# The mixer's output projection as a 2x2 block product with seven products, its difference operands formed in place

**Trace summary.** One profiled execution on the slowest core, in us unless ns is written; L12 is line 12 of the kernel. 1 busy time (PEld: TensorE's weight loads), 2 busy tenths in 40 slices (PEclk: granted clock), 3 DMA queues, 4 the chain that ended last, 5 costly groups with the idle time before them and its releaser, 6 DMA issues.

```text
span 2391.0 us, 33033 instructions
## 1 busy us (share of the span) xinstructions
PE 2318.7 (97%) x12306; PEld 1881.6 (79%) x12306; DVE 1582.6 (66%) x2066; ACT 889.7 (37%) x1383; POOL 1166.3 (49%) x699
## 2 busy tenths in 40 slices
PE   7999999999999998999999999999999999999996
PEld 5787777778888786778878777888777888788885
DVE  6657878876611648435776676656787666876788
ACT  4455464442200324553423323222363333434344
POOL 4355667663443535445233333334465545566664
PEclk9999999999999999999999999999999999999997
DMA  5323333337111353333122222222135444844221
GB/s 214 132 103 113 130 125 108 128 126 262 44 44 53 116 138 118 132 119 129 57 67 70 85 73 66 81 95 70 62 124 181 145 150 154 337 187 169 96 106 71
DMA packets 130087, 285.73 MB, mean 120 GB/s; under 512 B 13601, under 2 KB 49441, under 8 KB 125362
## 3 DMA queue, kind: packets, MB, share of 16 engines
q1 hardware_dynamic: 96672, 230.61, 27.5%
q10 hardware_dynamic: 33298, 53.56, 6.9%
HBM read 205.43 MB, written 78.72 MB: 119 GB/s over the span
## 4 chain that ended last, share of the span: by engine, by line
PE 45%; DVE 8%; issue 3%; DMA 2%; ACT 2%; POOL 1%; DVEq 0%; SPq 0%; ACTq 0%
PE pt L3744 15%; PE pt L3215 11%; PE wk L3744 6%; PE wk L3571 4%; PE pt L3571 3%; DMA eb<-o_d 1%; PE wk L3755 1%; PE wk L3656 1%; DVE darg L2750 1%; PE pt L3231 1%; DVE eb L2832 1%; PE wk L3694 1%; PE wk L3690 1%; PE wk L3689 1%; DVE ea L2834 0%
## 5 line engine op out<-in xcount | busy, mean ns | idle before, releaser
L834 POOL TENSOR_TENSOR w_hi<-w_raw,ones 128x1024 fp32r<-128x1024 f32 x70 | 136.8, 1954 | 542.0 <-PE pt L3215 503.3
L838 POOL TENSOR_TENSOR w_lo<-w_raw,w_hi 128x1024 fp32r<-128x1024 f32 x80 | 217.3, 2716 | 86.7 <-ACT w_hi L1110 65.5
L896 POOL TENSOR_TENSOR xl<-sraw,xh 128x512 fp32r<-128x512 f32 x80 | 137.6, 1730 | 81.0 <-ACT xh L1180 79.7
L979 POOL TENSOR_TENSOR wr_l<-raw,wr_h 128x512 fp32r<-128x512 f32 x80 | 137.0, 1718 | 81.2 <-ACT wr_h L1802 81.2
L3215 PE MATMUL pt<-h,w_hi 128*128 128x512 f32 x512 | 168.1, 409 | 0.0
L3215 PE MATMUL pt<-l,w_hi 128*128 128x512 f32 x512 | 158.5, 391 | 0.0
L3215 PE MATMUL pt<-h,w_lo 128*128 128x512 f32 x512 | 158.2, 390 | 0.0
L949 POOL TENSOR_TENSOR l<-kq,h 128x512 fp32r<-128x512 f32 x64 | 89.2, 1404 | 102.5 <-ACT h L1484 102.5
L979 POOL TENSOR_TENSOR wr_l<-fraw,wr_h 128x512 fp32r<-128x512 f32 x60 | 80.1, 1339 | 91.4 <-ACT wr_h L1802 91.4
L3215 PE MATMUL pt<-xh,w_hi 128*128 128x512 f32 x384 | 119.5, 393 | 0.6 <-ACT ea L1366 0.6
L3215 PE MATMUL pt<-xh,w_lo 128*128 128x512 f32 x384 | 118.7, 390 | 0.0
(11 more groups left out here) (669 smaller groups left out, 6726.1 us busy)
## 6 DMA issues: line engine op xcount, KB each, us to landing
w_raw<-ws_d SPq DMA_DIRECT2D x82, 512.0 KB, 3.4
fx_d<-stg SPq DMA_DIRECT2D x106, 256.0 KB, 2.8
sraw<-ws_d SPq DMA_DIRECT2D x32, 512.0 KB, 5.8
fraw<-ws_d SPq DMA_DIRECT2D x32, 512.0 KB, 5.0
raw<-ws_d SPq DMA_DIRECT2D x32, 512.0 KB, 8.6
kq<-ws_d SPq DMA_DIRECT2D x14, 1024.0 KB, 5.5
xs0f<-fx_d SPq DMA_DIRECT2D x10, 1024.0 KB, 4.9
xs1f<-fx_d SPq DMA_DIRECT2D x9, 1024.0 KB, 4.8
```

Source lines behind the costliest of these rows:

```text
L834: nc.gpsimd.tensor_tensor(out=w_hi[:, u, :], in0=w_raw[:, u, :], in1=zeros, op=ALU.add).then_inc(w_hi_done, 1)
L838: nc.gpsimd.tensor_tensor(out=w_lo[:, u, :], in0=w_raw[:, u, :], in1=w_hi[:, u, :].bitcast(f32), op=ALU.subtract).then_inc(w_split, 1)
L896: nc.gpsimd.tensor_tensor(out=lo, in0=sc_factor(n, SC_ORDER[i]), in1=hi.bitcast(f32), op=ALU.subtract).then_inc(sw_lo, 1)
L979: nc.gpsimd.tensor_tensor(out=low, in0=src, in1=high.bitcast(f32), op=ALU.subtract).then_inc(wl_done, 1)
```

**Timings so far.**

| what | value |
|---|---|
| time, median of 3 executions | 2393.75 us (2391.98 to 2397.63) |
| time of the profiled execution | 2392.79 us |
| its span, first to last instruction | 2391.0 us |
| TensorE matmuls busy | 2318.7 us, 97% of the span, 12306 matmuls |
| VectorE busy | 1582.6 us, 66% |
| ScalarE busy | 889.7 us, 37% |
| GpSimd busy | 1166.3 us, 49% |
| mean granted TensorE clock | 0.989 of full speed |

**Computes.**

```python
y_ssd = rmsnorm(yz, ssd_norm.reshape(SSD_GROUPS, -1)).reshape(bsz, length, D_MIX_SSD)   # scan result
v = causal_dwconv(sc_c * sc_h, sc_conv_w)
y_sc = sc_b * v * jax.nn.silu(z_sc)                                                      # branch
mix = jnp.concatenate([y_ssd, y_sc], axis=-1) @ w_out
x = x + rmsnorm(mix, norm_post)
gate = jax.nn.sigmoid(x @ w_ple_gate)
return x + gate * (p_i @ w_ple_proj)
```

**Modification.** The projection is written as C = A B in 2x2 blocks, where a block of the activations is the branch or the scan result in one half of the positions, and a block of the weights is half of `w_out` by rows and by columns. Seven products of differences and sums of blocks take the place of eight; each product has 4 tiles of 24 matmuls, 28 tiles and 672 matmuls in all. The differences of the activation blocks are formed by VectorE, in place of operands that are used up, and split again by ScalarE (high) and by VectorE or GpSimd (low). The sums of weight tiles are formed by VectorE from raw tiles that are loaded again; ScalarE makes the high part of every weight tile in place of GpSimd, which keeps the low part. Finished banks are copied out by ScalarE and added by VectorE to the blocks of the result; squares and their sums go by half tiles of 128x512.

```diff
+O_ORDER = (1, 2, 6, 7, 4, 5, 3)
+O_TILES = 4 * len(O_ORDER)
...
+    def o_operand(p, k):
+        a, b = cols(0), cols(1)
+        return {1: (sh[:, k, a], sh[:, k, b]), 2: (yh[:, k, a], yh[:, k, b]), 6: (sh[:, k, a], sh[:, k, b]),
+                7: (xl[:, k, a], sl[:, k, b]), 4: (yh[:, k, a], yl[:, k, a]), 5: (sh[:, k, a], sl[:, k, a]),
+                3: (yh[:, k, b], yl[:, k, b])}[p]
...
+            tile = O_FIRST + 2 * q + {1: 0, 2: 1, 6: 0, 7: 0, 4: 9, 5: 9, 3: 1}[O_ORDER[i]]
+            sp.dma_start(o_raw(g), halves(ws[tile, :, :])).then_inc(o_raw_in[g % 2], 16)
...
+        def o_rest(g):
+            hi, lo = o_slot(g)
+            pool.wait_ge(o_hi, O_HI + g + 1)
+            nc.gpsimd.tensor_tensor(out=lo, in0=o_factor(g), in1=hi.bitcast(f32), op=ALU.subtract).then_inc(o_lo, 1)
...
+        branch_copy(6)
+        o_high(0)
+        branch_high(6)
+        o_high(1)
+        branch_copy(7)
+        o_high(2)
+        branch_high(7)
+        for k in range(KT):
+            second_input(k)
...
-            TT(out=sl[:, i, :], in0=vbuf[:, i, :], in1=sh[:, i, :].bitcast(f32), op=ALU.subtract).then_inc(lo_done, 1)
+            TT(out=sh[:, i, cols(1)], in0=vbuf[:, i, cols(0)], in1=sh[:, i, cols(0)].bitcast(f32), op=ALU.subtract).then_inc(lo_done, 1)
...
+        def operand_sum(name, k):
+            count = O_SUMS.index((name, k))
+            a, b = cols(0), cols(1)
+            if name == "T1":
+                dve.wait_ge(lo_done, KT + k + 1)
+                ins = TT(out=vbuf[:, k, a], in0=vbuf[:, k, b], in1=vbuf[:, k, a], op=ALU.subtract)
+            elif name == "T3":
+                dve.wait_ge(val_done, KT + k + 1)
+                dve.wait_ge(o_t, O_T + count)
+                ins = TT(out=vbuf[:, k, b], in0=xbc[:, k, b], in1=vbuf[:, k, b], op=ALU.subtract)
+            elif name == "T2":
+                if k < 4:
+                    dve.wait_ge(mm_done, S_OUT)
+                else:
+                    dve.wait_ge(o_prod, O_PROD + 4)
+                dve.wait_ge(o_t, O_T + O_SUMS.index(("T1", k)) + 1)
+                ins = TT(out=o_second(k), in0=xbc[:, k, b], in1=vbuf[:, k, a], op=ALU.subtract)
+            else:
+                dve.wait_ge(lo_done, 2 * KT + k + 1)
+                dve.wait_ge(o_t, O_T + count)
+                ins = TT(out=xbc[:, k, a], in0=xbc[:, k, a], in1=o_second(k), op=ALU.subtract)
+            ins.then_inc(o_t, 1)
...
+        def weight_sum(g):
+            i, q = divmod(g, 4)
+            hi, lo = o_slot_raw(g)
+            raw = o_raw(g)
+            dve.wait_ge(o_raw_in[g % 2], O_RAW_IN + 16 * (g // 2 + 1))
+            dve.wait_ge(o_ext_in[q], O_EXT_IN[q] + {6: 32, 7: 48, 5: 64, 3: 80}[O_ORDER[i]])
+            if O_ORDER[i] == 6:
+                link(TT(out=hi, in0=hi, in1=lo, op=ALU.add))
+                ins = TT(out=raw, in0=hi, in1=raw, op=ALU.subtract)
+            elif O_ORDER[i] == 7:
+                ins = TT(out=raw, in0=raw, in1=lo, op=ALU.subtract)
+            elif O_ORDER[i] == 5:
+                ins = TT(out=o_kept(q), in0=o_kept(q), in1=raw, op=ALU.add)
+            else:
+                link(TT(out=raw, in0=raw, in1=lo, op=ALU.add))
+                dve.wait_ge(o_wsum, O_WSUM + o_sums_before(20 + q) + 1)
+                ins = TT(out=raw, in0=raw, in1=o_kept(q), op=ALU.subtract)
+            ins.then_inc(o_wsum, 1)
...
+            out = o_block(name, q)
+            TT(out=out, in0=out, in1=wk[:, q, :], op=ALU.add).then_inc(o_add, 1)
...
+        for k in range(6):
+            operand_sum("T1", k)
+            operand_sum("T3", k)
...
         branch(7)
-        for i in range(KT):
-            dve.wait_ge(hi_done, 2 * KT + i + 1)
-            TT(out=yl[:, i, :], in0=xbc[:, i, :], in1=yh[:, i, :].bitcast(f32), op=ALU.subtract).then_inc(lo_done, 1)
...
+        for k in range(KT):
+            second_input_low(k)
+        for k in range(6, KT):
+            operand_sum("T1", k)
+            operand_sum("T3", k)
+        for k in range(4):
+            operand_sum("T2", k)
+            operand_sum("T4", k)
+        for k in range(4, KT):
+            operand_sum("T2", k)
+            operand_sum("T4", k)
+            operand_low("T2", k - 4)
+        block_sum("C11", 0)
+        weight_sum(8)
+        for k in range(4, KT):
+            operand_low("T2", k)
+        weight_sum(9)
+        block_sum("C11", 1)
+        block_sum("C11", 2)
+        weight_sum(10)
+        block_sum("C11", 3)
+        for k in range(4):
+            operand_low("T4", k)
+        weight_sum(11)
+        for k in range(4, KT):
+            operand_low("T4", k)
+        for g in range(12, 16):
+            weight_sum(g)
...
+        half_scale(0, 4, bank(0))
+        block_sum("C22", 0)
+        weight_sum(24)
+        for q in range(3):
             residual(q)
-        last_squares(1)
+        block_sum("C22", 1)
+        weight_sum(25)
+        for q in range(3, 6):
+            residual(q)
+        block_sum("C22", 2)
+        weight_sum(26)
+        for q in range(6, KT):
+            residual(q)
+        square_sum(8)
+        block_sum("C22", 3)
+        weight_sum(27)
...
-        def mixer(j, u):
-            project(j * 4 + (S_OUT + 2 * u), j * 2 + (N_OUT + u - 1), 0, u, (sh, sl), (lo_done, KT), last=False)
-            project(j * 4 + (S_OUT + 2 * u + 1), None, 1, u, (yh, yl), (lo_done, 2 * KT), first=False)
...
+        def mixer_tile(g, between=None):
+            i, q = divmod(g, 4)
+            p = O_ORDER[i]
+            out = wk[:, q, :] if p in (2, 5, 3) else bank(q)
+            pe.wait_ge(o_lo, O_LO + g + 1)
+            pe.wait_ge(*{1: (evac_done, N_SB + 7 + q // 2), 2: (lo_done, 2 * KT + 1), 6: (o_copy, O_COPY + q + 1), 7: (o_copy, O_COPY + 4 + q + 1),
+                         4: (o_copy, O_COPY + 8 + q + 1), 5: (o_add, O_ADD + q + 1), 3: (o_add, O_ADD + 4 + q + 1)}[p])
+            w = o_slot(g)
+            for k in range(KT):
+                if q == 0:
+                    pe.wait_ge(*{1: (lo_done, KT + k + 1), 2: (lo_done, 2 * KT + k + 1), 6: (o_ld, O_LD + k + 1), 7: (o_lp, O_LP + k + 1),
+                                 4: (o_ld, O_LD + KT + k + 1), 5: (o_ld, O_LD + 2 * KT + k + 1), 3: (o_lp, O_LP + KT + k + 1)}[p])
+                x = o_operand(p, k)
+                at_ = slice(k % 4 * P, (k % 4 + 1) * P)
+                for n, (wt, xx) in enumerate(((w[0], x[0]), (w[0], x[1]), (w[1], x[0]))):
+                    ins = MM(out, wt[:, k // 4, at_], xx, start=p in (1, 2, 5) and k == 0 and n == 0, stop=k == KT - 1 and n == 2,
+                             skip_group_check=True)
+                if k == KT - 1:
+                    ins.then_inc(o_prod, 1)
```

More of the change, by code:

```diff
@@ L66 @@
 S_OUT, N_OUT = 20, 26
[L67 to L71, removed]
+S_GATE, N_GATE = 20, 26
+S_G, N_G = 28, 34
+S_U, N_U = 52, 58
+S_OUT2, N_OUT2 = 60, 66
+S_FF, N_FF = 68, 74
+O_FIRST = S_OUT + 4 * C
+O_SKIPPED = 4 * C + 2 * KT
+O_ORDER = (1, 2, 6, 7, 4, 5, 3)
+O_TILES = 4 * len(O_ORDER)
+O_SUMS = [(n, k) for n2 in (("T1", "T3"), ("T2", "T4")) for k in range(KT) for n in n2]
+O_HIGH = [(n, k) for n in ("T3", "T2", "T4", "B22", "T1") for k in range(KT)]
+O_LOW_DVE = [(n, k) for n in ("T2", "T4", "T1") for k in range(KT)]
+O_LOW_POOL = [(n, k) for n in ("T3", "B22") for k in range(KT)]
 B_MATRICES = 3
-B_TILE0 = (S_G + 4 * C + 2 * KT, S_G + 4 * C + KT, S_G + 4 * C)
-B_SKIPPED = 4 * C + B_MATRICES * KT
+B_TILE0 = (S_G + O_SKIPPED + 2 * KT, S_G + O_SKIPPED + KT, S_G + O_SKIPPED)
+B_SKIPPED = O_SKIPPED + B_MATRICES * KT
 B_ORDER = (1, 2, 6, 7, 5, 4, 3)
@@ L113 @@
 LN_READY = 1
+O_RAW_IN, O_EXT_IN = 64, (1 + len(LEVELS), 1, 1, 2)
+O_HI, O_LO, O_WSUM, O_PROD = C, C, 2 * C, 3 * C
+O_COPY, O_ADD, O_SQ, O_ACC = KT, 2 * C, C, C
+O_T, O_TH, O_LD, O_LP = C, KT, 64, 64
 class Chain:
@@ L404, in evacuated, with halves, o_slot, o_slot_raw @@
             eng.wait_ge(k_dve, K_DVE + k_dve_count(e, q))
+    def halves(ap):
+        return ap.rearrange("p (a n) -> p a n", a=2)
+    def o_slot(g):
+        if g in (0, 4, 8, 12, 16, 20, 24):
+            return halves(w_hi[:, 0, :]), halves(w_lo[:, 0, :])
+        if g % 4 == 2:
+            return halves(w_hi[:, 1, :]), halves(w_lo[:, 1, :])
+        if g in (1, 5, 9, 13):
+            return halves(os_b[0][:]), halves(os_b[1][:])
+        if g in (3, 7, 11):
+            return xl[:, 4:6, cols(1)], xl[:, 6:8, cols(1)]
+        r = 0 if g % 4 == 3 else 4
+        return sh[:, r:r + 2, cols(1)], sh[:, r + 2:r + 4, cols(1)]
+    def o_slot_raw(g):
+        if g % 2 == 0:
+            return halves(os_w[0][:, g // 2 % 2, :]), halves(os_w[1][:, g // 2 % 2, :])
+        if g in (1, 5, 9, 13):
+            return halves(acc_a[:]), halves(acc_b[:])
+        if g in (3, 7, 11):
+            return mm[:, 4:6, cols(1)], mm[:, 6:8, cols(1)]
+        r = 0 if g % 4 == 3 else 4
+        return os_s[:, r:r + 2, cols(1)], os_s[:, r + 2:r + 4, cols(1)]
+    def o_raw(g):
+        return halves(w_raw[:, g % 2, :])
+    def o_kept(q):
```

(282 more changed lines are left out.)

124 lines of the change are left out of this document (95 added, 29 removed).

**Estimate beforehand.** The prediction took TensorE to bound the output projection, with VectorE becoming as busy after the change. 21 us won less about 17 lost made it 4 to 5 us faster: 2389 us, range 2376 to 2405 us.

**Effect.** The kernel now needs 2.3% more time.

The changed kernel takes 2450.72 us (median of 4 executions, 2447.07 to 2451.78) against 2395.21 us for the kernel before in the same session: a ratio of 1.023, interval 1.0212 to 1.0248, slower by 55.5 us. The forecast was 2389 us.

A forecast was written before the change was run, and what follows sets the result against it.

The forecast's parts named there:

- 96 matmuls fewer save 21 us: Output projection: 96 of 768 matmuls go at an unchanged price each, winning 21 us on the path that sets the end.
- 17 us of waits: Output projection: TensorE's expected losses at the start, in the third and fourth products and in the last, about 17 us together.
- VectorE gets 108 operations on half tiles and 24 sums on whole ones: Output projection, about 150 us long: added VectorE work of 117 to 168 us makes it as busy as TensorE.
- twelve sums ahead of the branch's last group: Projection's start: difference sums delay that group to near 638 us, the first product wants it near 629.6; 8 to 9 us lost.
- In the third and fourth product 5 us are lost: There, weight sums and operand splits come from VectorE and GpSimd at about TensorE's pace; 5 us lost.
- In the last product 4 us are lost: Projection's last product: weight sums stand between residuals, so TensorE waits; 4 us lost.
- The hand-over to the gate: After the projection: matmuls fill only 17.43 of 20 us there, and this stays as it was.
- The way to slower: VectorE and GpSimd block each other throughout, some 30 us of waits, about 2403 us; slower by over 0.2%: chance 0.27.
- The forecast's 0.82 us: Output projection: price of one VectorE operation on 128x512, a half; a whole was priced at 1.2 to 3.3 us.

**Why the prediction was wrong.**

The forecast was 2389 us, 4 to 5 us faster, and the kernel became 55.5 us slower. The main cause: the order of loads in SyncE's queue. The extra raw tiles that a weight sum needs stood behind a load that waits until GpSimd has finished an earlier weight, so weights came one at a time, 12.3 to 13.1 us apart in the third product and 9.6 to 11.5 in the fourth, where TensorE uses one up in 5.5. With nothing changed but the order of loads (the extra tiles ahead of that load, the residual's tiles ahead too) the kernel took 2405.4 us, 12.6 us above the kernel before in place of 55.5: 43 of the 55 us.

Point by point:

- *96 matmuls fewer save 21 us at the same price each.* The number was right, the price was not. Before, the granted clock was 1.00 over the whole stage; after, it was 0.81 over the third and fourth product, with matmuls starting 0.42 us apart after a wait and 0.23 later. Of the 232.5 us that the stage now took, some 154 are the matmuls at the old pace, 53 are waits, and 23 came from slower matmuls, more than the saving. With all loads in order the stage took 184.9 us: 154 for the matmuls, 22 of waits, 7 of slower matmuls. The forecast had no term for the clock, though it expected 17 us of waits.
- *VectorE gets 108 operations on half tiles and 24 sums on whole ones, 117 to 168 us, and is as busy as TensorE.* The amount lay in the range, partly by luck: 146 us in all, with 106 operations on halves dearer than forecast (1.11 us in the mean, not 0.82) and 24 sums on wholes near the cheap end (1.29 us). But the stage lasted 232.5 us, and only over the first two products was VectorE nearly full (49 of 51 us).
- *At the start, twelve sums ahead of the branch's last group cost 8 to 9 us.* TensorE waited 7.25 us there, a little under the forecast. (The forecast's sum does not come out as written: 631.7 and 12 x 0.7 make 640.1 us and not 638. Measured was 636.9: VectorE left the normalisation at 624.0, and the group's own two operations took 1.22 and 0.69 us in place of 1.96 and 2.22.) But it is not a loss of its own: with the group put first the kernel took 2450.0 us, no less, since the wait returned, as 3.5 us in the second product and before the third (4.8 became 11.4 us). What costs is that VectorE has some 46 to 54 us of work almost without a pause between the first matmul and the first weight sum; TensorE has 43 for the first two products.
- *In the third and fourth product 5 us are lost, because weight sums and operand splits come at about TensorE's pace.* This is the step that failed. It counted the work of VectorE and GpSimd and not the path of one weight: load, sum, high part, low part, and then the next load. TensorE waited 30.1 us there while VectorE was busy 31 of 82 us and stood idle 4 to 10 us before a sum, for a tile that was loading. With the extra loads put ahead, and nothing else changed but where the residual's loads stand, the 30.1 us became 7.8.
- *In the last product 4 us are lost, because weight sums stand between residuals.* It was 15.3 us, by the same queue: an extra tile went out at 817.84, behind a raw load that had waited for GpSimd until 815.57, and VectorE stood idle 7.62 us for it. With all loads in order 4.4 us remained, which is what the forecast had for the engines' part.
- *The hand-over to the gate stays as it was.* That held: TensorE is busy 17.46 of the first 20 us of the gate's projection, against 17.43 before.
- *The way to slower: VectorE and GpSimd hold each other up, about 2403 us.* The slowdown of single operations is real (a sum of half a tile took up to 2.9 us beside GpSimd and 0.69 alone), but the whole sums, which this way priced at nearly 3 us, took 1.29 in the mean. With the two engines kept apart at the start and the loads left as they were, the kernel still took 2443.1 us. So that way to slower was there, but small, and its 2403 us was 9 us above the kernel before where 55 came.

The forecast therefore judged the engines' waits about rightly in sum: with all loads in order 22 us of waits remained where it had 17, and the kernel lands at 2405.4 us, just past the edge of its range of 2376 to 2405. It left out the load queue, whose order the change had rewritten. The rows before could not show it as a limit, for there DMA was busy 0.17 of the time; the program's order of loads could.

What stays open: with all loads in order the change still loses 12.6 us. The profiled execution of that kernel took 2400.9 us, 8 us above the profiled one before, and there about 22 us of waits and 7 us of slower matmuls stand against 22 us won. Of the waits, 12.1 us come up to the third product's first weight. With the branch's last group first and eight of GpSimd's low parts moved behind the second product these became 7.9 us, but the third product's further waits grew from 3.3 to 6.9, and nothing was gained in all (2407.0 us). Whether a third buffer for raw tiles, or fewer or earlier sums, would win was not tried.

**What to carry to other kernels.**

When a product is fed by sums of freshly loaded tiles, price the round trip of one tile, from its load to its last split, and read in the load queue's program order what every load stands behind: a load that could go holds still behind one that waits. If a stage slows down and no engine is full in it, look for such a chain before counting work. And count a wait of TensorE with what follows it: here 53 us of waits brought 23 us of slower matmuls.

**What the runs showed of the hardware.**

VectorE's sums do not share with GpSimd, they stand behind it. VectorE and GpSimd in the timeline of the kernel with all loads in order, the branch's last group first and GpSimd's low parts moved, one fence each:

```profile
654.15 0.69 DVE L2686 TENSOR_TENSOR xbc<-xbc,mm 128x512 f32<-128x512 f32 x1
654.76 2.90 DVE L2682 TENSOR_TENSOR mm<-xbc,vbuf 128x512 f32<-128x512 f32 x1
657.76 2.70 DVE L2686 TENSOR_TENSOR xbc<-xbc,mm 128x512 f32<-128x512 f32 x1
660.39 0.68 DVE L2682 TENSOR_TENSOR mm<-xbc,vbuf 128x512 f32<-128x512 f32 x1
```

```profile
654.28 2.83 POOL L1054 TENSOR_TENSOR w_lo<-w_raw,w_hi 128x1024 fp32r<-128x1024 f32 x1 [10.40 <-ACT w_hi L1563]
657.06 2.86 POOL L1054 TENSOR_TENSOR xl<-w_raw,xl 128x1024 fp32r<-128x1024 f32 x1
```

A sum of 128x512 takes 0.69 us alone and 2.90 beside GpSimd. GpSimd's first operation ends at 657.11 and VectorE's at 657.66; the second ends at 659.92 and VectorE's next at 660.46. Both times VectorE ends about 0.55 us after GpSimd, not far from its own length. GpSimd stands behind VectorE in turn: the low part of 128x1024 that starts at 654.28, inside a sum that ends at 654.84, takes 2.83 us, where the changed kernel's, with VectorE idle, took 2.34. The Trainium skill, page "SBUF — State Buffer", section "SBUF: two separate sides", says that a VectorE operation with two inputs in SBUF and a GpSimd operation that reads SBUF take a pair of ports in turn, whichever starts first holding it for its whole instruction, with the other fully blocked; the trace agrees, with 0.55 us from one end to the other. The forecast's 0.82 us for such a sum was a mean of eight in another stage of the kernel before, seven of 0.68 or 0.69 us and one of 1.75 beside GpSimd; here it is 0.69 us or up to 2.9, by what GpSimd does at that moment. The forecast took whole sums to be longer where GpSimd works at the same time; but in the kernel before it worked beside both lengths, and they differ in who started first:

```profile
649.09 2.40 POOL L838 TENSOR_TENSOR w_lo<-w_raw,w_hi 128x1024 fp32r<-128x1024 f32 x1
649.25 3.32 DVE L2398 TENSOR_TENSOR acc_a<-acc_a,eb 128x1024 f32<-128x1024 f32 x1 [3.52 <-ACT eb L1403]
...
779.61 1.22 DVE L2401 TENSOR_TENSOR acc_a<-acc_a,eb 128x1024 f32<-128x1024 f32 x1 [18.23 <-ACT eb L1403]
779.65 3.44 POOL L838 TENSOR_TENSOR w_lo<-w_raw,w_hi 128x1024 fp32r<-128x1024 f32 x1
```

Near 649 GpSimd was first and VectorE's sum took 3.32 us; near 779 VectorE was first by 0.04 us, its sum took 1.22, and GpSimd's operation 3.44 in place of 2.40.
